# Moving the base of two overlaid on-chip buffer plans up by 128 bytes

## The chip, the cores and the metric

The kernel runs on one core of one Trainium2 chip. The metric is the device time of one execution in microseconds (us), the median of several runs.

## What is computed

A trunk of two layers over 256 tokens of width 1024 with 16 learned tokens in front (272 in all). Each layer normalises, makes one wide projection, runs three mixers on its columns, gates and adds their results, projects back, and ends in a feed-forward part: dense in layer 0, top-2-of-8 experts in layer 1.

```python
for l in range(DEPTH):                                   # 2
    hn = rms_norm(h, norm_mix[l])
    z  = hn @ w_in[l] + b_in[l]                          # q, k, v, forget, conv, pool, 3 gates of 1024
    m  = sum(sigmoid(gate_b) * y_b for b in (attention, conv, pool))
    h  = h + m @ w_out[l]
    hn = rms_norm(h, norm_ffn[l])
    if l == 0: h = h + (silu(hn @ w_ff_gate) * (hn @ w_ff_up)) @ w_ff_down          # inner width 2816
    else:      h = h + sum(combine[:, e] * swiglu(hn, w_e_gate[e], w_e_up[e], w_e_down[e]) for e in range(8))
                                                         # inner width 3584, two experts of 8 per token
return h[:, 16:]
```

## The kernel before, in words

**Products.** Every large product is made in three parts. A float32 operand x is split into a high part x_hi (a rounded copy, type fp32r) and a low part x_lo = x - x_hi, and TensorE adds w_hi x_hi + w_hi x_lo + w_lo x_hi in one PSUM bank. One matmul contracts 128 rows.

**Weights.** Weights come from HBM in blocks of 1 MB, 128 partitions x 2048 float32. A block lands in a slot of `raw` (three slots in turn for layer 0 and the mixers, seven for the experts), ScalarE copies it into `w_hi` (L1260 in the mixers and the dense part, L1451 in the loop over experts, L1482 in the last pass) and VectorE subtracts into `w_lo` (L1540 in the mixers, L1882 for the experts); for part of the blocks of the mixers and the dense part GpSimd does the subtraction instead (L747). `w_hi` and `w_lo` have three slots of 8192 bytes each (`SPLIT`), so ScalarE waits with block b until TensorE is done with block b-3. SyncE issues all weight DMAs and waits for the low part of the block whose `raw` slot is reused.

**Stages.** The mixers and the dense part keep tokens along the columns: `project` (L833) has the weights as the stationary operand and the moving operand is a row of 272 (layer 1: often 256) columns of `hn_hi`/`hn_lo`, `att_hi`/`att_lo`, `conv_hi`/`conv_lo` or `pool_hi`/`pool_lo`; the dense down projection (L1034) does the same with `hid_hi`/`hid_lo`. The moving order for each contraction tile kt is high, low, high, and the tiles of these buffers are 1088 bytes apart. The experts are the other way round: `split_matmuls` (L1080) has the gathered tokens `xg_hi`/`xg_lo` or the hidden rows `act_hi`/`act_lo` stationary and moves 512 columns of `w_hi` or `w_lo`. The loop over experts has seven rounds of 42 blocks of 12 such matmuls; a last pass does 42 more blocks, with a further 8 matmuls of 512 columns per block on a second, smaller group of tokens (`more_matmuls`, L1178: 8 for each of the 42 blocks, stationary `xg_c` and `act_c`).

**Places.** Buffers that live through the whole kernel are allotted one after another by `sb`: `w_hi` at byte 16512 of each partition, `w_lo` at 41088, `hT` at 65664, `ident` at 74368, the packed small parameters `given` at 81088, and so on to 90336. Above that lie two plans that share the same bytes at different times: "mixers" (with "ffn" inside it) and "experts". `at` places the buffers of a plan one behind the other, each rounded up to 128 bytes, from `base` on, which is 90336 rounded up to 128, that is 90368. `raw` is at the base of both. A slot of `raw`, `w_hi` or `w_lo` is 8192 bytes, so all slots of one buffer have the same remainder modulo 256. Called the *place* below, this remainder is before the change:

| place 128 | place 0 |
|---|---|
| `w_hi`, `w_lo`, `hT`, `ident` (whole kernel) | `raw` (both plans) |
| `hid_lo`, `conv_lo`, `pool_hi`, `csq` (tile 0) | `gates`, `qkT`, `fbm`, `hn`, `hn_hi`, `hn_lo`, `vT`, `att_hi`, `att_lo`, `hid_hi`, `conv_hi`, `pool_lo`, `poolo`, `cy` (tile 0) |
| | `xg_hi`, `xg_lo`, `act_hi`, `act_lo`, `hacc`, `xs`, `ehid`, `esilu`, `ytok`, `xrow`, `xg_c`, `act_c` (experts) |

`given` is at place 192. In a buffer with tiles 1088 bytes apart, tile kt lies 64 kt further, so four tiles go through the places 0, 64, 128 and 192. The order of all work is written out by hand in one list of units, and nothing in it depends on an address.

Of the kernel before, what the change touches and what calls it, by code (L numbers as in the profile page):

```python
# [87 lines left out]
def trunk_program(nc, shapes, h0, constants, norm_ffn, w_in, w_attn_o, w_conv_o, w_pool_o, w_out, w_ff_gate, w_ff_up,  # L88
# [135 lines left out]
    with ctx:  # L224
# [89 lines left out]


        LINE = 128
        base = -(-nc.sbuf_base // LINE) * LINE
        top = {}

        def at(plan, name, shape, dt=F32, over=None):  # L320
# [1744 lines left out]
```

## Time and profile before

| | us |
|---|---|
| median of 3 runs | 1815.4 |
| lowest and highest of them | 1812.05, 1815.49 |
| the profiled execution, its own time | 1810.64 |
| span in the profile, first to last instruction | 1808.9 |

The profile is one execution. Busy shares: TensorE matmuls 96%, weight loads 83%, VectorE 71%, ScalarE 59%, GpSimd 18%; the mean granted TensorE clock is 0.979 of full speed. Up to about 716 us the kernel is in the mixers and the dense part; the loop over experts runs to about 1580 us, and the last pass to the end. Busy time of an engine is the time that its instructions cover; matmuls are pipelined, so one lasts longer on the page than the distance to the next. The distance is what counts, and it is read from stretches in which TensorE is never idle: length of the stretch by number of matmuls.

### The profile page before, as it was taken

How to read it: one execution, taken by the hardware profiler on the slowest of the kernel's cores; microseconds unless marked ns; L12 is line 12 of the kernel's file. 1: busy time of each engine (PE TensorE's matmuls, PEld its weight loads, DVE VectorE, ACT ScalarE, POOL GpSimd, SP SyncE). 2: the span in 40 equal slices, each digit the busy share in tenths (PEclk: the TensorE clock that was granted, in tenths of full speed). 3: DMA queues.
4: the chain of work that ended last, by engine and by line, in shares of the span. 5: the costliest groups of instructions: out<-in, count | busy, mean ns of one | idle time of the engine just before them, and what ended most of it. 6: DMA issues, size and time to landing. Idle time of an engine off the chain costs nothing.

```text
span 1808.9 us, 25641 instructions
## 1 busy us (share of the span) xinstructions
PE 1741.2 (96%) x9786; PEld 1509.2 (83%) x9786; DVE 1275.7 (71%) x1302; ACT 1062.5 (59%) x1014; POOL 331.8 (18%) x128
## 2 busy tenths in 40 slices
PE   7989989999899997999999999999999999999997
PEld 6988979999898897788888888888888888878885
DVE  7973653460598356888888888888888888855553
ACT  4565443434345543677777777777777777744442
POOL 0335226778013420010010100100100001000000
PEclk9999989999999998999999999999999999999998
DMA  6532434555453346899999999999999999965641
GB/s 225 178 117 94 140 116 152 175 167 181 143 172 129 111 140 256 331 367 353 395 372 355 367 381 375 375 363 369 375 356 383 378 365 374 361 220 200 219 174 24
DMA packets 137784, 467.09 MB, mean 258 GB/s; under 512 B 7488, under 2 KB 81264, under 8 KB 94704
## 3 DMA queue, kind: packets, MB, share of 16 engines
q1 hardware_dynamic: 133728, 451.62, 66.9%
q0 software_dynamic: 3984, 14.45, 2.9%
q8 instruction: 52, 0.85, 0.2%
q14 instruction: 20, 0.16, 0.0%
HBM read 457.63 MB, written 8.41 MB: 258 GB/s over the span
## 4 chain that ended last, share of the span: by engine, by line
PE 90%; DVE 5%; ACT 2%; issue 2%; DMA 0%; POOL 0%; DVEq 0%; POOLq 0%; ACTq 0%
PE bank L1080 52%; PE bank L833 24%; PE bank L1178 4%; PE bank L1034 3%; PE bank L1130 1%; DVE bank L1667 1%; ACT w_hi L1260 1%; PE bank L943 1%; DVE w_lo L1540 1%; DVE gates L1762 1%; PE bank L1206 1%; PE bank L848 1%; PE bank L966 1%; PE bank L967 1%; PE bank L876 0%
## 5 line engine op out<-in xcount | busy, mean ns | idle before, releaser
L1882 DVE TENSOR_TENSOR w_lo<-raw,w_hi 128x2048 fp32r<-128x2048 f32 x336 | 767.2, 2291 | 173.4 <-ACT w_hi L1451 98.9
L1451 ACT ACTIVATE w_hi<-raw 128x2048 fp32r<-128x2048 f32 x294 | 564.5, 1920 | 178.0 <-PE bank L1080 178.0
L833 PE MATMUL bank<-hn_hi,w_hi 128*128 128x272 f32 (+1 forms) x1152 | 348.0, 302 | 22.7 <-DVE hn_lo L1564 8.6
L1080 PE MATMUL bank<-w_hi,xg_hi 128*128 128x512 f32 x896 | 357.8, 399 | 2.6 <-DVE hid_c L2024 1.9
L1080 PE MATMUL bank<-w_hi,xg_lo 128*128 128x512 f32 x896 | 353.3, 394 | 0.0
L833 PE MATMUL bank<-hn_hi,w_lo 128*128 128x272 f32 (+1 forms) x1152 | 338.2, 294 | 0.0
L833 PE MATMUL bank<-hn_lo,w_hi 128*128 128x272 f32 (+1 forms) x1152 | 337.6, 293 | 0.0
L747 POOL TENSOR_TENSOR w_lo<-raw,w_hi 128x2048 fp32r<-128x2048 f32 (+1 forms) x53 | 240.1, 4547 | 240.2 <-ACT w_hi L1260 240.2
L833 PEld LDWEIGHTS bank<-hn_hi,w_hi 128*128 128x128 f32 x1152 | 224.6, 195 | 30.5 <-issue 19.2
L1080 PE MATMUL bank<-w_lo,xg_hi 128*128 128x512 f32 x896 | 244.2, 394 | 0.0
L833 PEld LDWEIGHTS bank<-hn_lo,w_hi 128*128 128x128 f32 x1152 | 225.7, 196 | 0.5
L833 PEld LDWEIGHTS bank<-hn_hi,w_lo 128*128 128x128 f32 x1152 | 224.8, 195 | 0.0
L1260 ACT ACTIVATE w_hi<-raw 128x2048 fp32r<-128x2048 f32 (+1 forms) x92 | 173.5, 1888 | 67.7 <-PE bank L1034 36.9
L786 POOL TENSOR_TENSOR held<-spare 128x1 f32<-128x1 f32 x16 | 21.4, 1334 | 1002.8 <-ACT ytok L1473 415.7
L1080 PEld LDWEIGHTS bank<-w_hi,xg_hi 128*128 128x128 f32 x896 | 168.9, 189 | 40.6 <-issue 2.8
L1080 PEld LDWEIGHTS bank<-w_lo,xg_hi 128*128 128x128 f32 x896 | 168.7, 188 | 39.7
L1080 PEld LDWEIGHTS bank<-w_hi,xg_lo 128*128 128x128 f32 x896 | 168.9, 188 | 37.4
L1080 PE MATMUL bank<-w_hi,act_hi 128*128 128x512 f32 x448 | 178.6, 399 | 0.0
L1080 PE MATMUL bank<-w_hi,act_lo 128*128 128x512 f32 x448 | 176.7, 394 | 0.0
L1080 PE MATMUL bank<-w_lo,act_hi 128*128 128x512 f32 x448 | 140.7, 395 | 0.0
L1540 DVE TENSOR_TENSOR w_lo<-raw,w_hi 128x2048 fp32r<-128x2048 f32 x39 | 88.9, 2283 | 38.9 <-ACT w_hi L1260 38.8
L1482 ACT ACTIVATE w_hi<-raw 128x2048 fp32r<-128x2048 f32 x39 | 74.7, 1915 | 61.5 <-PE bank L1178 61.5
(331 smaller groups left out, 1990.7 us busy)
## 6 DMA issues: line engine op xcount, KB each, us to landing
raw<-in_w_e SPq DMA_DIRECT2D x336, 1024.0 KB, 6.8
raw<-in_w_in SPq DMA_DIRECT2D x42, 1024.0 KB, 4.9
raw<-in_w_ff_gate SPq DMA_DIRECT2D x11, 1024.0 KB, 5.0
raw<-in_w_ff_up SPq DMA_DIRECT2D x11, 1024.0 KB, 5.1
raw<-in_w_ff_down SPq DMA_DIRECT2D x10, 1024.0 KB, 4.7
raw<-in_w_out SPq DMA_DIRECT2D x8, 1024.0 KB, 4.6
raw<-in_w_attn_o SPq DMA_DIRECT2D x4, 1024.0 KB, 4.8
fbm<-f_rows POOLq DMA_DIRECT2D x2, 1088.0 KB, 6.6
```

The source lines that it names most:

```text
L747: pool.tensor_tensor(block_shape(w_lo, n % SPLIT, n), block_shape(raw, n % RING, n), block_shape(w_hi, n % SPLIT, n).bitcast(F32), ALU.sub ...
L786: pool.tensor_tensor(held[:, :], spare[:, 0:1], spare[:, 1:2], ALU.add).then_inc(held_step, 1)
L833: mm = nc.tensor.matmul(bank[:, t0:L], w_part[:, kt, c0:c0 + P], x, start=(kt == 0 and n == 0), stop=(kt == kts - 1 and n == 2))
L848: mm = nc.tensor.matmul(bank[:, 0:L], ones[:, :], sq[:, kt, :], start=(kt == 0), stop=(kt == KD - 1))
L1034: mm = nc.tensor.matmul(banks[d][:, 0:L], w_part[:, kt, d * P:(d + 1) * P], x[:, f, :], start=(f == 0 and n == 0), stop=(f == FT - 1 and n ...
L1080: mm = nc.tensor.matmul(bank[:, :], lhs, w[:, k, c:c + BANK], start=(first and n == 0), stop=(last and n == total - 1))
L1178: mm = nc.tensor.matmul(bank[:, :], x, w[:, k, c:c + BANK], start=(first and n == 0), stop=(last and n == total - 1))
L1260: a_(block_shape(w_hi, n % SPLIT, n), block_shape(raw, n % RING, n), ACT.Copy).then_inc(block_high, 1)
L1451: a_(w_hi[:, b % SPLIT, :], raw[:, b % RAW, :], ACT.Copy).then_inc(hi_ready, 1)
L1482: a_(w_hi[:, b % SPLIT, :], raw[:, b % RAW, :], ACT.Copy).then_inc(hi_ready, 1)
L1540: v.tensor_tensor(block_shape(w_lo, n % SPLIT, n), block_shape(raw, n % RING, n), block_shape(w_hi, n % SPLIT, n).bitcast(F32), ALU.subtra ...
L1882: v.tensor_tensor(w_lo[:, b % SPLIT, :], raw[:, b % RAW, :], w_hi[:, b % SPLIT, :].bitcast(F32), ALU.subtract).then_inc(lo_ready, 1)
```

## The change

`base` is computed so that its remainder modulo 256 is 128. With 90336 as the end of the other buffers it becomes 90496 in place of 90368. Every buffer of the two plans moves up by 128 bytes; the top of the higher plan goes from 221312 to 221440, under the limit of 229368. No instruction, no DMA, no semaphore and no order changes. `w_hi`, `w_lo`, `hT`, `ident`, `given` and the other buffers below the base stay.

```diff
         LINE = 128
-        base = -(-nc.sbuf_base // LINE) * LINE
+        base = -(-(nc.sbuf_base - LINE) // (2 * LINE)) * 2 * LINE + LINE
         top = {}
```

## Rows read from the trace of the kernel before

**Rows 1.** The page's head and busy times by engine.

```profile
span 1808.9 us, 25641 instructions
PE 1741.2 (96%) x9786; PEld 1509.2 (83%) x9786; DVE 1275.7 (71%) x1302; ACT 1062.5 (59%) x1014; POOL 331.8 (18%) x128
```

**Rows 2.** The chain that ended last, shares by engine.

```profile
PE 90%; DVE 5%; ACT 2%; issue 2%; DMA 0%; POOL 0%; DVEq 0%; POOLq 0%; ACTq 0%
```

**Rows 3.** Busy time by stretch, two expert rounds, one dense stretch, one at the start.

```profile
core 0: us, PE busy (x) PEld busy (x) DVE busy (x) ACT busy (x) POOL busy (x), PEclk, DMA share, GB/s
845.00:966.50 121.50, 121.50 (x547) 98.97 (x545) 106.05 (x67) 89.55 (x62) 7.57 (x4) 1.00 0.96 377
966.50:1088.00 121.50, 121.50 (x547) 98.97 (x545) 106.06 (x67) 89.54 (x62) 7.50 (x4) 1.00 0.95 368
...
300.00:360.00 60.00, 60.00 (x478) 60.00 (x477) 27.78 (x20) 24.62 (x30) 44.99 (x11) 1.00 0.54 176
...
8.70:10.50 1.80, 1.80 (x5) 1.33 (x5) 0.00 (x0) 0.00 (x0) 0.00 (x0) 1.00 1.06 399
```

**Rows 4.** Chain in order of time, in the expert loop: start, length, what.

```profile
989.59 16.73 PE bank L1080 x72
1006.32 0.44 PE bank L1130 x4
1006.76 16.73 PE bank L1080 x72
```

**Rows 5.** Costliest groups: the splits of a weight block on three engines.

```profile
L1882 DVE TENSOR_TENSOR w_lo<-raw,w_hi 128x2048 fp32r<-128x2048 f32 x336 | 767.2, 2291 | 173.4 <-ACT w_hi L1451 98.9
L1451 ACT ACTIVATE w_hi<-raw 128x2048 fp32r<-128x2048 f32 x294 | 564.5, 1920 | 178.0 <-PE bank L1080 178.0
L747 POOL TENSOR_TENSOR w_lo<-raw,w_hi 128x2048 fp32r<-128x2048 f32 (+1 forms) x53 | 240.1, 4547 | 240.2 <-ACT w_hi L1260 240.2
```

**Rows 6.** By tile: small VectorE subtractions, ns min/median/max.

```profile
L1564 DVE TENSOR_TENSOR hn_lo<-hn,hn_hi x24: 432/436/443, 15.9 to 481.8; 128x272 fp32r<-128x272 f32 x24
...
L1690 DVE TENSOR_TENSOR pool_lo<-poolo,pool_hi x4: 435/438/442, 110.5 to 570.5; 128x272 fp32r<-128x272 f32 x4
...
L1693 DVE TENSOR_TENSOR conv_lo<-csq,conv_hi x4: 435/438/442, 111.2 to 571.2; 128x272 fp32r<-128x272 f32 x4
```

**Rows 7.** By tile: weight loads of TensorE, ns min/median/max.

```profile
L1080 PEld LDWEIGHTS bank<-w_hi,xg_hi x553: 187/188/192, 900.2 to 1496.5; 128*128 128x128 f32 x185
...
L833 PEld LDWEIGHTS bank<-att_hi,w_hi x64: 187/188/192, 213.6 to 676.6; 128*128 128x128 f32 x64
```

**Rows 8.** Chain over two stretches of 45 us, one piece each.

```profile
299.92 45.14 PE bank L833 x358
...
417.91 45.12 PE bank L1034 x361
```

**Rows 9.** Timeline of ScalarE and VectorE in an expert round.

```profile
1003.58 1.92 ACT L1451 ACTIVATE w_hi<-raw 128x2048 fp32r<-128x2048 f32 x1 [0.87 <-PE bank L1080]
...
1006.85 0.59 ACT L1464 ACTIVATE act_hi<-bank 128x512 fp32r<-128x512 f32 x1
1007.33 1.92 ACT L1451 ACTIVATE w_hi<-raw 128x2048 fp32r<-128x2048 f32 x1
...
1009.28 4.55 DVE L1882 TENSOR_TENSOR w_lo<-raw,w_hi 128x2048 fp32r<-128x2048 f32 x2 [0.86 <-ACT w_hi L1451]
```

**Rows 10.** `raw` on SyncE, 1000 to 1100 us: issue to landing.

```profile
DMA to landing us min/median/max: 6.0/6.9/8.1
```

**Rows 11.** GpSimd on the chain, ahead of the dense down projection.

```profile
409.49 4.60 POOL w_lo L747
```

## The prediction

> **What bounds the kernel now.** I read the page's head first, then the chain, then the stretches. TensorE is busy for 1741.2 of 1808.9 us [rows 1] and holds 90% of the chain [rows 2]. The stretches say where nothing else could matter: in each expert round of 121.50 us TensorE is busy for all 121.50, at a granted clock of 1.00, while VectorE is busy for 106 and ScalarE for 89.5 [rows 3]; the rounds repeat to the hundredth. So the experts last as long as their matmuls are apart. That distance is 16.73 / 72 = 232.4 ns for 512 columns [rows 4]. In the mixers and the dense part the same is true of the long projection stretches [rows 3, 8]; between them lie short dependent steps of VectorE and ScalarE (5% and 2% of the chain).
>
> **What the change can touch.** It adds and removes no instruction. It can only act through an operation whose duration depends on where its operands lie. Within a plan all buffers move together, so their relation to each other stays. Two things are new: the place itself of each moved buffer, and its relation to the buffers that stay (`w_hi`, `w_lo`, `hT`, `ident`). I take the operations one by one.
>
> *VectorE, w_lo from raw and w_hi* (336 of 2291 ns for the experts [rows 5]). Before, the two inputs are at places 0 and 128, afterwards both at 128. The trace has both relations in a smaller operation: hn_lo from hn and hn_hi, both inputs always at the same place, takes 436 ns at the median, and pool_lo and conv_lo, whose inputs are 128 apart, take 438 [rows 6]. The 24 hn_lo cover all four places and spread from 432 to 443. From 272 to 2048 elements is (2291 - 436) / 1776 = 1.04 ns per element, the same pace as in the small ones, so there is no stall in the large one that the move could take away. Cost: 0. Bounds: the small pairs differ by 2 ns of 437, which is 10 ns on a w_lo at most, either way. Its cover: each round has 121.50 - 106.05 = 15.45 us of idle VectorE over 42 subtractions, 0.37 us each. At the tightest spot, a block whose high part waited behind act_hi, the subtraction starts at 1009.28 [rows 9] and ends 2.29 later at 1011.57; the matmuls that read it begin one block (12 x 232.4 = 2.79 us) after 1009.38, at 1012.17. That leaves 0.60 us. Ten ns vanish in either.
>
> *ScalarE, w_hi from raw* (1920 ns [rows 5]): one input, place 0 to 128; 89.5 of 121.5 us busy, so again covered, by 0.76 us a block. Cost 0.
>
> *GpSimd, w_lo* (53 of 4547 ns [rows 5]): the trace has no other GpSimd operation of this kind to compare with, so the bounds are only its cover. In the dense stretch a block feeds 48 matmuls of 126 ns, 6.05 us, against 4.6 us; it may grow by 30% before it decides, and what it saves stays hidden. One of them is on the chain as it stands, 4.60 us before the down projection [rows 11]. I take 0; 10% either way on that one would be 0.5 us.
>
> *DMA into raw.* Destination place 0 to 128, source unchanged. In an expert round the engines' share is 0.95 to 0.97 at 368 to 377 GB/s [rows 3]: nearly full, so this deserves care. A transfer lands 6.9 us after its issue (8.1 at most) [rows 10]. Seven slots give a block 7 x 2.89 = 20.2 us, less some 4.3 for both splits, so 15.9 us for issue and landing: 7.8 us of room for a single one. The rate has less: it may fall by about 4% before the share reaches one. At the start, while the small parameters land at place 192 among others, the same engines move 399 GB/s at a share of 1.06, 376 per unit, against 385 in the experts [rows 3]: no sign of a price for a place other than 0. Cost 0.
>
> The Trainium skill, in "DMA: Bandwidth & Descriptors", section "How a descriptor splits into AXI transactions", says that a transaction starts at a 256-byte boundary and that a descriptor that starts off it pays for extra beats. If that held for writes into the on-chip buffer, an 8192-byte row would take 260 beats for 256, an estimate of 1.6% from that page, under the 4% that are free.
>
> *TensorE, the mixers and the dense part.* Stationary weights stay at 128; the moving buffers go up by 128. A tile of 1088 bytes goes through all four places in turn, so the move permutes the pairs of places and leaves their multiset as it was. conv (high at 0, low at 128) and pool (high at 128, low at 0) swap roles. Cost 0.
>
> *TensorE, the experts.* Moving weights stay at 128, stationary tokens go from 0 to 128: the pair goes from different to equal, for 336 x 12 + 42 x 8 = 4368 matmuls, 4368 x 232.4 ns = 1015 us. Here the trace can't show the case itself, and it is where all the uncertainty is. For no effect: a weight load takes 188 ns (187 to 192) both with stationary xg at 0 under weights moving at 128 and with stationary w at 128 under att moving through all four places, 128 among them [rows 7]. For an effect: two stretches of identical matmuls, 272 columns, same clock, differ. Over hn, where high and low are at the same place, they are 45.14 / 358 = 126.1 ns apart; over hid, where high and low are 128 apart, 45.12 / 361 = 125.0 [rows 8]. That is 0.87%, and places are the only difference I can name. But what differs there is how one moving operand follows another, and in the experts all moving operands stay at 128. So I take 0, with 0.87% either way as the nearest bound: 4368 x 2.0 ns = 8.8 us.
>
> The Trainium skill, "SBUF — State Buffer", section "Who interferes with whom", says that TensorE's two read ports are independent and that TensorE never waits on anyone. By that rule this sum is 0 without bounds; the 126.1 against 125.0 above does not sit easily with it, which is why the bounds stay.
>
> **Sum.** Against the profiled execution's own 1810.64 us the sum of changes is 0. That execution lies 0.26% under the median of the runs, 1815.4, and the forecast goes by the median: **1815 us**.
>
> **The rivals.**
> - *Equal places slow the experts' matmuls.* Weight loads and moving reads meet at the same place. TensorE has no idle time there, so this counts from the first ns. At 0.87%: 1815.4 + 8.8 = 1824 us. For: [rows 8] show that places can cost. Against: [rows 7].
> - *Equal places speed them.* Same mechanism, other sign, 1815.4 - 8.8 = 1807 us. For: 232.4 ns for 512 columns is 19 ns more than 512 / 2.4 = 213.3, so there is something to gain, and of the two signs it is the one with room. Against: the same.
> - *VectorE or ScalarE becomes the bound of the round.* Needs w_lo over 2.29 + 0.37 = 2.66 us. At 2.75 us, 8 passes x 42 x 0.09 = 30 us, 1845 us. [Rows 6] speak against it.
> - *DMA becomes the bound*, if rows landing off 256 cost over 4%: at 6%, 2% of the eight passes of about 121 us, 19 us, 1835 us. Against it is the start's rate [rows 3].
> - *The change doesn't do what it says.* The base does move: 90336 - 128 rounded up to 256, plus 128, is 90496. But a relation of places may exist only at a finer grain than 128 (64 bytes or less), and then nothing at all moves; that is the forecast.
>
> **How the numbers follow.** No effect 0.60; faster matmuls 0.20; slower matmuls 0.10; VectorE or ScalarE 0.05; DMA 0.03; small gains on GpSimd and the chain's short steps 0.02. Faster by over 0.2% (3.6 us, about what a measurement of this kernel can tell from no change) is 0.22, slower 0.18, within it 0.60. The range must leave out no more than 0.2: it takes in both matmul cases, with the spread of the runs (3.4 us) beyond them: 1803 to 1828. The likeliest case's own range is 1811 to 1819.
>
> **What would show it.** Right: 16.73 us for 72 matmuls again, rounds of 121.50, w_lo near 2291 ns, w_hi near 1920, the landing near 6.9 us, and 126.1 and 125.0 ns in the two stretches. Wrong: any other length for the 72 matmuls with TensorE still fully busy (the pair of places), or idle TensorE in the rounds behind w_lo (VectorE) or behind a landing (DMA). I would be wrong most cheaply on the 232.4 ns, since nothing before shows that number at equal places.

## The result, and the profile after

| | before | after |
|---|---|---|
| median of 4 runs, us | 1813.92 | 1791.08 |
| lowest and highest | 1812.05, 1815.49 | 1789.53, 1792.10 |
| span in the profile | 1808.9 | 1787.7 |

The kernel became faster by 1.26%: the ratio is 0.9874, with a 95% interval of 0.9857 to 0.9891. The forecast was no change, 1815 us, with a range from 1803 to 1828; the measured time lies below it. One more run of the kernel before has moved its median from 1815.4 to 1813.92.

Busy time by stretch in the profile after, two expert rounds and the dense stretch that answer to [rows 3] (us, busy time and instructions of each engine, granted clock, DMA share, GB/s):

```profile
842.81:961.80 118.99, 118.99 (x546) 98.66 (x545) 105.78 (x67) 89.56 (x62) 7.49 (x4) 1.00 0.98 377
961.80:1080.75 118.95, 118.95 (x546) 98.66 (x545) 105.78 (x67) 89.54 (x62) 7.42 (x4) 1.00 0.98 378
300.00:360.00 60.00, 60.00 (x478) 60.00 (x478) 28.26 (x20) 24.34 (x30) 44.98 (x11) 1.00 0.54 175
```

A round now takes 118.95 to 118.99 us in place of 121.50, and TensorE is still busy for all of it. The dense stretch has the same 478 matmuls in 60 us as before. The chain in order of time, after, in the expert loop and in the stretches of [rows 8] (start, length, what):

```profile
961.81 21.78 PE bank L1080 x96
983.59 0.44 PE bank L1130 x4
984.03 16.36 PE bank L1080 x72
```

```profile
299.99 45.02 PE bank L833 x357
...
417.98 45.10 PE bank L1034 x361
```

72 matmuls of 512 columns take 16.36 us where they took 16.73 [rows 4]: 227.2 ns against 232.4, or 0.37 us / 72 = 5.1 ns less each. The 272-column matmuls are where they were: 45.02 / 357 = 126.1 ns over hn and 45.10 / 361 = 124.9 over hid, against 126.1 and 125.0 [rows 8]. The other engines' durations, by tile (ns min/median/max), and the weight loads:

```profile
L1882 DVE TENSOR_TENSOR w_lo<-raw,w_hi x336: 2280/2293/2295, 719.5 to 1765.3; 128x2048 fp32r<-128x2048 f32 x168
L1564 DVE TENSOR_TENSOR hn_lo<-hn,hn_hi x24: 434/439/443, 16.0 to 482.1; 128x272 fp32r<-128x272 f32 x24
L1080 PEld LDWEIGHTS bank<-w_hi,xg_hi x565: 187/188/193, 900.1 to 1497.7; 128*128 128x128 f32 x189
```

VectorE's w_lo is at 2293 ns at the median (2292 before, by the same view), hn_lo at 439 (436), and the weight load at 188 (188), although its matmuls are 5.1 ns closer together. So what was won lies in the distance between the experts' matmuls: 4368 x 5.1 ns = 22 us, and the spans differ by 21.2 us. Of these, by the starts of the rounds, 2.5 us fall before the second round, 15.1 us in the six full rounds that follow, and 3.6 us behind them.

The last part would have been larger by 1.3 us. Early in the last pass the chain of both profiles goes for 5.4 us over ScalarE and VectorE, while TensorE is busy for only half of the time. The twelve expert matmuls behind that then take 3.04 us in the profile before and 4.37 in the one after, where the granted clock fell to 0.67 (the number after the busy times). Before and after:

```profile
1606.45:1609.49 3.04, 3.04 (x13) 2.52 (x14) 0.43 (x1) 0.21 (x1) 0.00 (x0) 1.00 0.84 321
```

```profile
1588.26:1592.63 4.37, 4.37 (x13) 3.53 (x14) 0.42 (x1) 0.21 (x1) 0.00 (x0) 0.67 0.63 231
```

The clock didn't fall there in the profile of e1 below, whose twelve matmuls take 3.03 us behind the same wait, so the loss doesn't come with equal places.

### The profile page after: what moved, and what is told of

Same layout as the page of the kernel before. It is cut to its first block, busy times and chain, and to the rows that moved or that the text cites. A ratio compares the mean times of both kernels' runs of the same rounds, so it can differ in the third digit from the quotient of the medians.

```text
span 1787.7 us, 25641 instructions
## 1 busy us (share of the span) xinstructions
PE 1720.0 (96%) x9786; PEld 1507.4 (84%) x9786; DVE 1274.7 (71%) x1302; ACT 1062.5 (59%) x1014; POOL 330.5 (18%) x128
## 4 chain that ended last, share of the span: by engine, by line
PE 90%; DVE 5%; ACT 2%; issue 2%; DMA 0%; POOL 0%; DVEq 0%; POOLq 0%; ACTq 0%
PE bank L1080 51%; PE bank L833 24%; PE bank L1178 4%; PE bank L1034 3%; PE bank L1130 1%; DVE bank L1667 1%; ACT w_hi L1260 1%; PE bank L943 1%; DVE w_lo L1540 1%; DVE gates L1762 1%; PE bank L1206 1%; PE bank L848 1%; PE bank L966 1%; PE bank L967 1%; PE bank L876 0%
## 5 line engine op out<-in xcount | busy, mean ns | idle before, releaser
L747 POOL TENSOR_TENSOR w_lo<-raw,w_hi 128x2048 fp32r<-128x2048 f32 (+1 forms) x53 | 240.1, 4546 | 240.2 <-ACT w_hi L1260 240.2
L1080 PE MATMUL bank<-w_lo,xg_hi 128*128 128x512 f32 x896 | 240.0, 390 | 0.0
```

The costliest lines, as they stand in the source:

```text
L747: pool.tensor_tensor(block_shape(w_lo, n % SPLIT, n), block_shape(raw, n % RING, n), block_shape(w_hi, n % SPLIT, n).bitcast(F32), ALU.sub ...
L1080: mm = nc.tensor.matmul(bank[:, :], lhs, w[:, k, c:c + BANK], start=(first and n == 0), stop=(last and n == total - 1))
```

## The experiments

Three theories were set against each other. *A (pair)*: what counts is the distance, modulo 256 bytes, between the place of the stationary and that of the moving operand. *B (own place)*: the stationary operand's own place counts. *C (raw)*: `raw` now lies at the place of the split weights, and ScalarE's and VectorE's traffic disturbs TensorE less.

### e1_w_down: the weights move instead

```diff
+        pad_a = sb("pad_a", [P, 32])
         w_hi = sb("w_hi", [P, SPLIT, HB], F32R)
         w_lo = sb("w_lo", [P, SPLIT, HB], F32R)
+        pad_b = sb("pad_b", [P, 32])
```

> The split weights w_hi and w_lo go from place 128 to place 0 (128 bytes of padding ahead of them and 128 behind), and everything behind them, both plans included, keeps its place within 256 bytes: raw, the gathered tokens and the hidden rows of the experts stay at 0. So stationary tokens and moving weights are at equal places, as in the changed kernel, but at 0 and not at 128. Theory A (pair): the distance between the places of the stationary and the moving operand counts; a round of the experts takes 118.95 us as in the changed kernel, the kernel about 1791 us. Theory B (own place): stationary operands at 128 are quick and at 0 slow whatever the weights do; a round takes 121.50 us, the kernel about 1814 us. Theory C (raw): what counts is that raw and the split weights are at equal places, since ScalarE and VectorE then read and write beside TensorE at equal places; they are equal here, so 118.95 us as well.

Measured: ratio to the kernel before 0.9883 (0.9859 to 0.9907), median 1790.64 us; rounds of 119.07 us. The chain in one round:

```profile
962.45 21.78 PE bank L1082 x96
984.24 0.44 PE bank L1132 x4
984.67 16.40 PE bank L1082 x72
```

B falls: the stationary operands never left place 0, and the matmuls are as quick as in the changed kernel. Equal places at 0 are as good as equal places at 128.

### e2_behind_128: only the expert buffers behind raw move

The lines that move them; `at` also rounds up relative to the shift:

```diff
         raw = at("experts", "raw", [P, RAW, HB])
+        shift["experts"] = 128
+        top["experts"] += 128
```

> Only the buffers of the expert plan behind raw move up by 128 bytes (gathered tokens, hidden rows, results); raw, the mixers and the dense part stay as in the kernel before. Theory A (pair) and theory B (own place): a round takes 118.95 us, the kernel about 1791 us. Theory C (raw): raw and the split weights are still 128 apart, so 121.50 us and about 1814 us.

Measured: ratio 0.9876 (0.9859 to 0.9894), median 1791.72 us; rounds of 119.0 us, and in the chain:

```profile
964.53 21.81 PE bank L1084 x96
```

C falls, since `raw` stayed at 0. The whole gain comes with the buffers of the expert plan behind `raw`. Some of these are read and written by VectorE and ScalarE, so their traffic could still be what counts. The starts of single matmuls speak against it. Between two neighbouring matmuls of the experts during which VectorE does nothing there are 231.9 ns before and 227.1 after (239 and 198 pairs), and 232.5 and 227.2 where it is busy throughout. For ScalarE it is 232.0 and 226.8 idle, 232.3 and 227.4 busy. The step of about 5 ns is there without their traffic.

### e3_raw_alone: only raw moves

```diff
+        top["experts"] = base + LINE
         raw = at("experts", "raw", [P, RAW, HB])
-        top["mixers"] = top["ffn"] = base + 4 * RING * HB
+        top["experts"] += LINE
+        top["mixers"] = top["ffn"] = base + 2 * LINE + 4 * RING * HB
```

> Only raw moves to place 128 (by 128 bytes); all other buffers of both plans move by 256 and so keep their places. Theory A (pair) and theory B (own place): a round takes 121.50 us, the kernel about 1814 us. Theory C (raw): 118.95 us and about 1791 us.

Measured: one run, 1815.54 us; rounds of 121.50 us to the hundredth:

```profile
972.01 22.30 PE bank L1082 x96
```

This is the counterpart of the last run: `raw` alone gives nothing. As all other plan buffers moved by 256 bytes here, it also shows that 256 bytes leave the expert matmuls as they were. One thing did change with `raw` at 128: the landing of the dense part's blocks, whose rows are 1024 bytes. DMA issues of this run, and of the run before it with `raw` at 0 (KB, median us to landing):

```profile
raw<-in_w_ff_gate SPq DMA_DIRECT2D x11, 1024.0 KB, 5.2
```

```profile
raw<-in_w_ff_gate SPq DMA_DIRECT2D x11, 1024.0 KB, 5.0
```

The other kernels agree: all seven with `raw` at 0 show 5.0 in this line, the seven with `raw` at 128 show 5.1 to 5.3.

### e4_behind_64, e5_behind_192, e6_behind_96: other distances

The same edit as in e2_behind_128, with 64, 192 and 96 in place of 128.

> As the run that moves the expert buffers behind raw, but by 64 bytes: stationary operands at 64 (gathered tokens, hidden rows), moving weights at 128. Theory A (pair): a distance of 64 is neither of the two seen, a round takes between 118.95 and 121.50 us if the cost falls with the distance, and one of the two ends if there are only two classes. Theory B (own place): not 0 any more, so nearer 118.95 us. Theory C (raw): 121.50 us.

> The expert buffers behind raw lie 192 bytes higher than before: stationary operands at place 192, moving weights at 128, so the stationary one is 64 above the moving one, where the run at 64 had it 64 below (round of 119.86 us, 228.9 ns a matmul). Theory A1 (pair, by distance in either direction): 119.86 us again. Theory A2 (pair, one direction only: the cost grows with how far the moving operand lies above the stationary one, modulo 256: 0, 64, 128, 192 bytes cost 0, 2.2, 5.9 and then some 9 ns): 504 matmuls of 235.5 ns, a round of about 123.0 us. Theory B (own place) is out already.

> The expert buffers behind raw lie 96 bytes higher than before: 32 below the weights' place. If the cost is smooth in the distance: between 226.7 and 228.9 ns, about 227.8, a round of 119.4 us. If it goes by steps of 64 bytes: that of the run at 64, 119.86 us, or, since 96 is not a multiple of 64 and each operand then straddles one more such piece, more than that.

Measured: one run each, 1799.62, 1814.63 and 1816.01 us. The first piece of a round in the chain, for 64, 192 and 96 in this order:

```profile
965.72 21.99 PE bank L1084 x96
```

```profile
967.66 22.40 PE bank L1084 x96
```

```profile
967.33 22.41 PE bank L1084 x96
```

By length over 96, with the kernel before and the changed one:

| stationary place, moving at 128 | 0 | 64 | 96 | 128 | 192 |
|---|---|---|---|---|---|
| ns per 512-column matmul | 232.3 | 229.1 | 233.4 | 226.9 | 233.3 |
| a round, us | 121.50 | 119.86 | 121.87 | 118.97 | 122.00 |

So distance counts with its sign: 64 below costs 2.2 ns more than equal, 64 above costs 6.4 (A1 falls). A2's order is right (0, 64, 128, 192), but its 9 ns are not: at 192 the cost is 6.4. It isn't smooth either: 32 bytes below the weights is as bad as the worst. At 2.4 GHz, the clock granted in these stretches, the 233.3 ns are 560 cycles. The quickest pieces of the changed kernel, 2.72 us for 12 matmuls in its last pass, are 226.7 ns, or 544 cycles, 16 fewer. The kernel before sat near the slow end.

### e7_tiles_equal and e8_tiles_apart: the same question for stationary weights

```diff
-        hn_hi = at("mixers", "hn_hi", [P, KD, L], F32R)
-        hn_lo = at("mixers", "hn_lo", [P, KD, L], F32R)
+        LP = 320
+        hn_hi = at("mixers", "hn_hi", [P, KD, LP], F32R)[:, :, 0:L]
+        hn_lo = at("mixers", "hn_lo", [P, KD, LP], F32R)[:, :, 0:L]
```

e7 has it on top of the changed kernel, e8 on the kernel before.

> On top of the changed kernel, the tiles of hn_hi and hn_lo lie 1280 bytes apart in place of 1088 (five times 256), so that every moving operand of the projections in the mixers and the dense part starts at place 128, that of the weights. Theory A (pair): the 272-column matmuls over hn go from 126.1 ns towards 272 x 17 / 16 / 2.4 GHz = 120.4 ns (the experts' 226.7 ns at equal places are 512 x 17 / 16 / 2.4), 3456 x 5.7 = 20 us at most, some 15 us where TensorE is the bound: about 1776 us. If the pair counts only where the weights are the moving operand: 126.1 ns and 1791 us. In layer 1 most of these matmuls start 64 bytes further, at 192, and may gain less or nothing.

> The kernel before with the same wider tiles of hn_hi and hn_lo: every moving operand over hn starts at place 0, 128 from the stationary weights. Theory A (pair): 126.1 ns or more over hn (120.4 + 5.9 = 126.3 ns by the experts' difference), the kernel at 1814 us or a little slower. If the wider tiles help in themselves, because all tiles follow one another at one place: the same gain as in the run with equal places, some 15 us under 1814. The experts stay at 121.50 us a round in any case.

Measured: e7 0.9876 (0.9858 to 0.9893) of the kernel before, median 1791.46 us, the time of the changed kernel without it; e8 one run, 1810.94 us. I had expected 1776 us of e7. The chain over the stretch of [rows 8], e7 and then e8:

```profile
299.88 45.12 PE bank L834 x360
```

```profile
299.98 45.09 PE bank L834 x356
```

Over hn e7 has 125.3 ns and e8 126.7, where tiles that rotate through all four places have 126.1. The pair acts here too, but equal places are not the 120.4 ns I expected. Layer 1's last projection, 256 columns that start 64 bytes into the tile, shows a larger step, in the kernel before and in e8:

```profile
689.91 10.18 PE bank L833 x86
```

```profile
689.92 10.09 PE bank L834 x89
```

118.4 ns against 113.4: here moving operands at 64 under stationary weights at 128 are quick.

### e9_tiles_at_64, e10_tiles_at_192, e11_tiles_at_0: the other places, on the changed kernel

The wider tiles of e7 are moved on:

```diff
+        top["mixers"] += 192            # place 64; 64 for place 192, 128 for place 0
         hn_hi = at("mixers", "hn_hi", [P, KD, LP], F32R)[:, :, 0:L]
+        top["mixers"] += 192            # for 64 and 192
         hn_lo = at("mixers", "hn_lo", [P, KD, LP], F32R)[:, :, 0:L]
```

> The changed kernel with hn_hi and hn_lo in tiles 1280 bytes apart that start at place 64, the stationary weights at 128. The run with all tiles at 0 had its 256-column matmuls of layer 1 (which start 64 bytes further, at 64) at 113.3 ns, which is 256 x 17 / 16 / 2.4 GHz, where 118.3 is usual. If that pair (moving 64, stationary 128) is good in itself, the 272-column matmuls now go from 126.1 to near 120.4 ns, about 15 us of the kernel, to 1776 us; if a row of 272 columns can't end on such a step, they stay between 125 and 126.7 ns and the kernel at 1791. Layer 1's 256-column ones now start at 128, equal to the weights; by the experts' best pair they would be at 113.3 ns too.

> The same with the tiles at place 192, which completes the four places for 272 columns: known are 126.7 ns at 0 and 125.4 at 128. If the cost depends on the pair, one of 64 and 192 is at 120.4; if 272 columns can't do better, 125 to 126.7 at all four. Layer 1's 256-column ones start at 0: between 113.3 and 120 ns.

> The changed kernel with the tiles at place 0: 272 columns at 126.7 ns (0.6 more, some 2700 matmuls, 1.6 us lost), 256 columns of layer 1 at 113.3 (5 ns less, 768 matmuls, up to 3.8 us won): about 1789 us against the changed kernel's 1791, the experts at 118.98 us a round. It would beat both kernels by a hair.

Measured: e9 0.9887 (0.9871 to 0.9904), median 1790.17 us; e10 one run, 1793.62; e11 0.9896 (0.9880 to 0.9913), median 1790.8. The chain over hn, e9, e10 and e11:

```profile
267.89 42.18 PE bank L836 x342
```

```profile
299.91 45.09 PE bank L836 x356
```

```profile
299.95 45.09 PE bank L835 x356
```

At place 64 it is 123.3 ns, at 192 and at 0 126.7. None reaches 120.4. In layer 1's last projection, whose 256 columns start 64 bytes further, e11 has the expected 113.4 (10.09 us for 89 matmuls). e9, with the moving operand at 128 like the weights, has 120.0 (10.20 us for 85) and not the 113.3 that I expected. e10, with it at 0, has 120.0 by the starts of the matmuls, apart from two waits.

e9 took up to 2.8 ns from each matmul over hn and still isn't faster than the changed kernel. In the dense part, where 1056 of these matmuls run, the reason can be seen. Busy time from 264 to 411 us, the changed kernel and then e9:

```profile
264.00:411.00 147.00, 146.82 (x1139) 146.41 (x1140) 72.21 (x59) 62.69 (x76) 99.39 (x22) 0.98 0.48 158
```

```profile
264.00:411.00 147.00, 144.62 (x1146) 142.61 (x1144) 80.17 (x53) 62.72 (x75) 102.07 (x22) 0.99 0.48 158
```

1056 x 2.8 = 3.0 us were to be won; TensorE's idle time grows from 0.18 to 2.38 us. The chain of e9 names what it then waits for:

```profile
348.62 0.44 DVE hidden L1808
...
349.08 0.44 ACT hid_hi L1419
...
349.65 3.82 DVE hid_lo L1797
353.47 0.36 DVE hidden L1808
...
354.19 1.91 ACT w_hi L1263
...
356.17 4.62 POOL w_lo L750
...
360.82 9.17 PE bank L836 x72
```

A subtraction of 128x272 that takes 0.44 us elsewhere in the kernel lasts 3.82 while GpSimd works on a weight block, and behind it come the split on ScalarE and 4.62 us on GpSimd. In the changed kernel the subtraction is slow too (2.77 us at the median, 3.37 in e9), but TensorE doesn't wait: it was just hidden and no longer is.

### e12_both_layers: the best place for each layer

The wider tiles at place 0, read from column 16 (64 bytes) in layer 0 and from column 0 in layer 1, on the changed kernel. The diff is cut down to its main lines.

```diff
+        hn_hi, hn_lo = ([t[:, :, c:c + L] for c in (META, 0)] for t in (hn_hi_whole, hn_lo_whole))
...
-                    return hn_hi[:, kt, :], hn_lo[:, kt, :]
+                    return hn_hi[l][:, kt, :], hn_lo[l][:, kt, :]
```

> The changed kernel with tiles 1280 bytes apart, read from column 16 on in layer 0 and from column 0 on in layer 1, so that the 272-column matmuls of layer 0 and the 256-column ones of layer 1 all start at place 64, with the stationary weights at 128. From the runs with all tiles at 64 and at 0: 123.3 ns over hn in layer 0 and 113.3 ns in layer 1's gates and last projection, 126.7 for layer 1's 272-column ones. By the matmuls alone: 2256 x 2.8 + 768 x 5 = 10 us, 1781 us. But the run at 64 showed that the dense stretch of layer 0 has a second bound right behind (hid_lo on VectorE waits for GpSimd, and TensorE then for both), so its 1056 matmuls give nothing: some 7 us less at most, 1784 to 1790 us. The experts stay at 118.98 us a round.

Measured: ratio 0.9868 (0.9849 to 0.9887), median 1789.48 us, 1788.00 to 1793.21. That is inside the expected 1784 to 1790, but its interval overlaps that of the changed kernel almost wholly. The matmuls are as quick as expected in layer 0:

```profile
285.93 19.11 PE bank L836 x155
```

19.11 / 155 = 123.3 ns. In layer 1 they are not. The last projection has its operands at the same places as in e11, moving at 64 and stationary at 128. e11 and then e12:

```profile
689.99 10.09 PE bank L835 x89
```

```profile
689.91 10.13 PE bank L836 x86
```

That is 113.4 ns in e11 and 117.8 in e12, where 113.3 was expected. e11's own gates of layer 1 show both values at these places too: by the starts of the matmuls, seven tiles of 24 matmuls are 117.6 to 117.8 ns apart and sixteen 113.4 to 114.3. So for 256 columns the two places don't settle the distance, and what else does is open. The experts' matmuls show no such split: the piece of 96 takes 21.78 or 21.79 us in each of six rounds of the changed kernel. That e12 beats the changed kernel isn't shown.

## Why the prediction was wrong

**What bounds the kernel**: right. The distance of the experts' matmuls made the change, with TensorE busy in the whole round on both sides.

**VectorE, ScalarE, GpSimd**: right, 0. w_lo, w_hi and hn_lo are within 3 ns of their old values, and GpSimd's w_lo has a mean of 4546 ns against 4547 [rows 5].

**DMA into raw**: right in its effect. The landing in the expert loop went from 6.9 us [rows 10] to 7.2, but e2 with `raw` at 0 has the longer one too (7.1 against 6.8 before, as medians of all 336), and e3 with `raw` at 128 has 6.8: it comes from the quicker rounds, not from the place. For the 1024-byte rows of the dense part there is a price for being off 256, 0.2 us of 5.0 per block, hidden. The evidence I gave from the start of the kernel was weaker than I wrote: 377 GB/s at a share of 0.96 and 368 at 0.95 [rows 3] are 393 and 387 per unit, not 385, so that the start's 376 lies 3 to 4% lower, about as much as the rate had to spare. e3 is what shows the effect to be nothing. The rule cited from the Trainium skill, "DMA: Bandwidth & Descriptors", "How a descriptor splits into AXI transactions", points the same way: 128 bytes off, it would charge four extra beats for a row of either length, by my estimate from that page 12.5% of a 1024-byte row and 1.6% of an 8192-byte one. The measured 0.2 of 5.0 us is 4%, and the runs don't show the beats.

**TensorE, mixers and dense part**: right, 126.1 and 125.0 ns stayed (126.1 and 124.9). The argument by permuted pairs held.

**TensorE, experts**: this is the step that failed. I wrote that "I take 0, with 0.87% either way as the nearest bound". It is 2.2%, 5.1 ns in place of 2.0 at most. Three things went wrong in it. The rows for no effect [rows 7] were of the wrong quantity: a weight load over the experts' tokens is shown at 187 or 188 ns at the median in every kernel here, whether its matmuls are 227 or 233 ns apart, so its duration could tell nothing of the pair. The bound came from two averages over rotating places [rows 8], which hide the differences between single places; with a fixed place the spread is 123.3 to 126.7 ns for 272 columns and 226.9 to 233.4 for 512. And the discount on it, that "in the experts all moving operands stay at 128", left out that there the pair itself went from different to equal. The rival "equal places speed them", given 0.20 and 1807 us, had the mechanism and the sign; its price was 40% of the true one. The remark beside it was the better guide: 19 ns lie between 232.4 and 213.3, and at equal places the distance falls to 227.2.

The rule that the sum was weighed against, "SBUF — State Buffer", section "Who interferes with whom" of the Trainium skill, has TensorE's two read ports independent and TensorE waiting on no one. The measurements decide against a reading of it by which places can't matter: moving only the expert buffers behind `raw`, the stationary operands among them (e2, e4 to e6), changes the distance between matmuls by up to 6.5 ns, and moving only the weights (e1) gives the same gain as e2. What in the chip makes it so, two reads that meet or something else, is not shown by these runs.

## What to carry to other kernels

Where TensorE is busy without a break, compute the distance between its matmuls over a long piece of the chain, and compare it between products of the same shape: a difference at equal clock can be a difference of places. Then give each pair of operands a fixed remainder modulo 256 bytes and try the four multiples of 64, by moving one buffer at a time. The best one wasn't the same for both kinds of product here: equal places where 512 columns of weights move, the moving operand 64 below where 272 columns of tokens do. Measure the distance again in every stretch, as e12 didn't get in layer 1 what e11 had at the same places. When an unknown effect is to be bounded from averages, the single cases behind an average can lie well outside it, so the bound is too narrow.

## What was not expected of the hardware

- The distance between matmuls depends on where the stationary operand lies relative to the moving one: 226.9, 229.1, 232.3 and 233.3 ns for 512 columns with the stationary one 0, 64, 128 bytes below and 64 above. For equal places it is the relation that counts: both at 0 is as good as both at 128 (e1).
- At fixed places several distances are multiples of 16 cycles of 2.4 GHz: 113.3 ns (272 cycles) for 256 columns, 126.7 (304) for 272, 226.7 (544) and 233.3 (560) for 512. Others are not: 123.3 ns are 296 cycles and 229.1 are 550.
- With stationary weights, 272 columns are quickest 64 bytes below the weights' place (123.3 ns), not at equal places (125.3). 256 columns are quickest there too (113.4 ns), but not always: 117.8 stands beside it at the same places (e11, e12).
- The duration that the profile shows for a weight load, 187 or 188 ns, doesn't move with any of this.
- 1024-byte rows land 0.2 us of 5.0 later per 1 MB when the destination is 128 bytes off a multiple of 256; 8192-byte rows show no such price.
